# State pass of a hybrid decoder layer: where VectorE takes the next group's statistics, and where ScalarE norms its fourth run

**Profiler page.** How to read it: one execution, slowest core, us unless ns; L and a number is a source line. 1 busy time by engine, 2 the same in 40 slices (tenths; PEclk the granted TensorE clock), 3 DMA queues, 4 the chain that set the end, 5 groups by cost and what they waited for, 6 DMA issues and landing times.

```text
span 2626.2 us, 50874 instructions; the slowest of 8 cores (2618.2 to 2626.2 us)
## 1 busy us (share of the span) xinstructions
PE 2385.0 (91%) x14486; PEld 1177.1 (45%) x14486; DVE 1874.2 (71%) x3832; ACT 1527.8 (58%) x3289; POOL 1130.1 (43%) x1542
## 2 busy tenths in 40 slices
PE   1888879999999999999999994799999999999997
PEld 1334434444544544454545553344444444444443
DVE  3566647777777777777777774588787878778785
ACT  1666646666666676666666664365564646465462
POOL 2122044444443444344434442355554554645554
PEclk9898889999999999999999996899999999999999
DMA  9897222334421222110000025321112010211101
GB/s 177 161 157 142 64 88 40 58 59 77 77 47 28 50 49 43 32 41 33 32 18 34 33 73 171 105 81 65 65 41 73 33 73 28 79 34 64 49 33 49
DMA packets 75538, 174.38 MB, mean 66 GB/s; under 512 B 7465, under 2 KB 44841, under 8 KB 74578
## 3 DMA queue, kind: packets, MB, share of 16 engines
q1 hardware_dynamic: 48274, 128.10, 14.4%
q0 software_dynamic: 26992, 43.03, 12.7%
HBM read 180.03 MB, written 51.40 MB: 88 GB/s over the span
## 4 chain that ended last, share of the span: by engine, by line
PE 63%; DVE 14%; ACT 9%; issue 9%; DMA 2%; POOL 2%; DVEq 1%; ACTq 0%; another core or an unknown queue 0%; POOLq 0%; SPq 0%
PE bank L997 21%; PE bank L803 14%; PE bank L1009 12%; ACT P L1030 2%; DVE mrow L1557 2%; DVE bank L1552 2%; DMA w_ga<-w_ada 2%; DVE ya L1633 2%; ACT sq L1030 2%; PE bank L744 2%; ACT L1030 2%; PE bank L726 1%; PE bank L906 1%; PE bank L824 1%; DVE stats L1418 1%
## 5 line engine op out<-in xcount | busy, mean ns | idle before, releaser
L997 PE MATMUL bank<-h2T,w_up 128*128 128x512 bf16 x2816 | 613.5, 380 | 19.8 <-DVE acc L1749 13.9
L997 PEld LDWEIGHTS bank<-h2T,w_up 128*128 128x128 bf16 x2816 | 275.3, 98 | 356.1 <-issue 28.1
L1009 PE MATMUL bank<-w_down_sb,fbuf 128*128 128x512 bf16 x1408 | 307.6, 379 | 0.1
L1030 ACT ACTIVATE acc<-bank,cb,cw 128x512 f32<-128x512 f32 x352 | 272.9, 781 | 35.7 <-POOL fbuf L1966 34.0
L1746 DVE SCALAR_TENSOR_TENSOR acc<-bank,cw,acc 128x511 f32<-128x511 f32 x352 | 261.5, 743 | 43.9 <-ACT acc L1030 36.7
L1749 DVE SCALAR_TENSOR_TENSOR acc<-bank,cw,acc 128x510 f32<-128x510 f32 x352 | 263.4, 748 | 37.0 <-DVE acc L1746 0.5
L1826 POOL TENSOR_TENSOR rn<-mv,small 128x1 f32<-128x1 f32 x162 | 40.1, 247 | 525.2 <-DVE mv L1423 524.3
L1966 POOL TENSOR_TENSOR fbuf<-acc,acc 128x512 bf16<-128x512 f32 x176 | 223.9, 1272 | 31.0 <-ACT acc L1030 26.3
L1009 PEld LDWEIGHTS bank<-w_down_sb,fbuf 128*128 128x128 bf16 x1408 | 136.9, 98 | 161.4 <-issue 0.6
L1030 ACT ACTIVATE halo<-bank 128x2 f32<-128x2 f32 x352 | 60.4, 172 | 221.7 <-PE bank L997 160.6
L1552 DVE COPY_PREDICATED bank<-cst,bank 128x256 f32<-128x256 int32 x264 | 110.9, 420 | 109.8 <-PE bank L906 109.7
(11 more groups left out here) (251 smaller groups left out, 4796.5 us busy)
## 6 DMA issues: line engine op xcount, KB each, us to landing
xr<-x_main SPq DMA_DIRECT2D x33, 512.0 KB, 5.3
s_x<-xr SPq DMA_DIRECT2D x33, 512.0 KB, 3.8
xa<-s_x SPq DMA_DIRECT2D x33, 512.0 KB, 3.5
xb<-s_x SPq DMA_DIRECT2D x32, 512.0 KB, 3.4
out<-xb SPq DMA_DIRECT2D x32, 512.0 KB, 2.6
xr<-x_pre SPq DMA_DIRECT2D x31, 512.0 KB, 8.2
s_up<-w_up POOLq DMA_DIRECT2D x8, 1408.0 KB, 17.7
w_up<-s_up SPq DMA_DIRECT2D x11, 1024.0 KB, 9.7
```

The lines of the kernel that those rows point to most:

```text
L997: m = te.matmul(bk[:, :], lhsT=w_up[c // 4][:, kc, (c % 4) * 128:(c % 4 + 1) * 128], rhs=h2T[:, kc, :], start=(kc == 0), stop=(kc == KC - 1))
L1009: m = te.matmul(bk[:, :], lhsT=fbuf[:, kk, s * 128:(s + 1) * 128], rhs=w_down[:, kk, half * 512:(half + 1) * 512], start=(kk == 0), stop=( ...
L1030: ac.activation(out=out, in_=in_, func=func, **kw).then_inc(s.sem, s.up(*event))
```

**Timings so far.**

| what | value |
|---|---|
| time before, median of 3 runs | 2634.57 us (2630.47 to 2637.1) |
| the profiled execution's own time | 2627.74 us |
| span of its slowest core | 2626.2 us (cores: 2618.2 to 2626.2) |
| TensorE busy, share of the span | 91% |
| VectorE, ScalarE, GpSimd busy | 71%, 58%, 43% |
| 0 to 100 us from the page's slices | DMA at 0.9 or more, the first weights arrive |
| 200 to 300 us: TensorE, VectorE, ScalarE busy | 85.6, 66.3, 63.4 us of 100 |
| 200 to 300 us: granted TensorE clock | 0.88 of full speed |
| 500 to 560 us: TensorE busy | 58.1 us of 60, granted clock 1.00 |

**Computes.**

```python
h = layer_norm(x) * (1.0 + scale1) + shift1
proj = h @ w_in[l]
log_a = jax.nn.log_sigmoid(lra @ gla_w_lr[l] + gla_b_lr[l]) / GLA_TAU
...
# gla_chunked, along the sequence:
def step(state, inp):
    q_i, k_o, v_i, dec = inp
    o = jnp.einsum('bhik,bhkv->bhiv', q_i, state)
    state = state * dec[:, :, 0, :, None] + jnp.einsum('bhjk,bhjv->bhkv', k_o, v_i)
    return state, o
```

**Patch.** Two of the ordered lists are changed; no operation is added or removed. In VectorE's step the statistics of all four runs of the next group stand at the start, ahead of the first `z`; before, the third stood after the first sum `G` and the fourth after the fourth one, ahead of the third weights. In ScalarE's step the norm of the second run moves ahead of the third weights, and that of the fourth ahead of the fourth weights.

```diff
 ACT_PRE = [("lra", "g", 0), ("z", "g", 0), ("z", "g", 1), ("kT", "b", 0), ("kT", "b", 1), ("ln0", "b", 0), ("w", "g", 0), ("z", "g", 2), ("w", "g", 1), ("ln", "n", 0),
-           ("z", "g", 3), ("w", "g", 2), ("ln", "n", 1), ("ln", "n", 2), ("w", "g", 3), ("ln", "n", 3), ("xT", "n", 0), ("xT", "n", 2)]
+           ("z", "g", 3), ("ln", "n", 1), ("w", "g", 2), ("ln", "n", 2), ("ln", "n", 3), ("w", "g", 3), ("xT", "n", 0), ("xT", "n", 2)]
...
-DVE_PRE = [("ln0", "b", 0), ("ln", "n", 0), ("ln", "n", 1), ("z", "g", 0), ("z", "g", 1), ("w", "g", 0), ("G", "b", 0), ("ln", "n", 2), ("z", "g", 2), ("G", "b", 1), ("w", "g", 1),
-           ("G", "b", 2), ("z", "g", 3), ("G", "b", 3), ("ln", "n", 3), ("w", "g", 2), ("G", "b", 4), ("w", "g", 3), ("G", "b", 5),
+DVE_PRE = [("ln0", "b", 0), ("ln", "n", 0), ("ln", "n", 1), ("ln", "n", 2), ("ln", "n", 3), ("z", "g", 0), ("z", "g", 1), ("w", "g", 0), ("G", "b", 0),
+           ("z", "g", 2), ("G", "b", 1), ("w", "g", 1), ("G", "b", 2), ("z", "g", 3), ("G", "b", 3), ("w", "g", 2), ("G", "b", 4), ("w", "g", 3), ("G", "b", 5),
            ("xT", "n", 1), ("xT", "n", 3), ("G", "b", 6), ("G", "b", 7)]
```

**Outcome.** Change in run time: -0.69%.

The kernel took 2616.8 us (median of 4 runs, 2614.9 us the shortest) against 2635.8 us (also of 4): a ratio of 0.9931 with a 95% interval of 0.9911 to 0.9950. Executions in which one die was disturbed, with a lower clock on its cores, are left out of the ratios, and where a profile has such a die its steps are read on the other die's cores. On another chip the same pair gave 0.9937 (0.9922 to 0.9952): 2615.0 against 2631.0 us, means of the runs counted. The forecast was 2618 us, 2609 to 2629.

A forecast was written before the change was run, and what follows sets the result against it. In the state pass, the first 300 us, no single engine was taken as the limit. A 17.5 us gain less 2.7 us of scan delay, about 15 us, plus 2 us for the clock gave 2618 us, range 2609 to 2629.

The forecast's parts named there:

- The chain: State pass, step ends: transposes wait about 4.2 us each for VectorE's fourth statistics, GpSimd's small operations and ScalarE's norm.
- The bank that holds the gain back: Step end: norm 3.4 us earlier, not all arriving; third and fourth transposes need the bank freed by VectorE's sum.
- Seven steps of 2.5 us: State pass: each of seven steps becomes 2.5 us shorter, 17.5 us in all.
- 17.5 less 2.7: State pass: 17.5 us gained over seven steps, less 2.7 us of scan delay in three steps with three rows.
- A delay of 0.9 us in each step after three rows: Step start: two added sets of statistics delay the scan 0.9 us in each of three three-row steps, 2.7 us.
- The clock: Shorter idle before the transposes may keep TensorE's clock at its higher level: 0 to 8 us, 2 counted.
- What stands behind simply starts earlier: Stages behind the state pass: TensorE is busy at 99% and they simply start earlier.

**Why the prediction was right, and which of its terms were not.**

The main cause: the statistics of a group's fourth run stood late in VectorE's list, and TensorE's transposes waited for them through GpSimd and ScalarE. Moving them to the start of the step made the kernel 16 to 18 us faster (ratio 0.9931 on one chip, 0.9937 on another). The gain has two parts: the wait itself, and the slower clock at which TensorE worked after it. The state pass works in steps, one for each group of four runs; from its first low-rank product to TensorE's last product for `G` it took 269.0 us before and 253.9 us with the change (medians of the cores). With VectorE's list alone changed it took 255.4 us, and with only the fourth run's statistics moved 255.3 us; with ScalarE's list alone changed the kernel was slower, 1.0035 (1.0021 to 1.0048).

**The chain, right.** The forecast read a pause of some 4.2 us before the transposes as the price of the late fourth norm. At the ends of the second to the sixth step, on one core, that wait fell from 21.2 to 4.1 us.

**The bank that holds the gain back, right.** The forecast let only part of the earlier norm arrive, since the last transposes need a bank that VectorE frees after the last key weights. The wait for it is there, on one core 1.4 to 1.7 us in each of the third to the sixth step. With the freeing sum put ahead of the weights it was gone, and the second, third and sixth step, on which all cores agree after the change, took 92.0 instead of 94.5 us together.

**Seven steps of 2.5 us, too many and too much.** The forecast multiplied the gain of one step by seven. The last group has three runs and no fourth, so in the seventh step no fourth statistics could be moved: 26.76 us before, 26.75 after. At the end of the first step a wait for the norm of 3.6 to 9.8 us was left, by core. And in the five steps between, the wait by itself was worth less than 2.5 us. With the kernel before and twelve spare matmuls in TensorE's pause, which keep the wait but restore the clock, the second, third and sixth step took 100.7 us together, with the change 94.5: 2.1 us each. Over the whole pass that difference was 10.4 us on the same four cores (264.2 against 253.8), where the forecast had 17.5 less 2.7.

**A delay of 0.9 us in each step after three rows, right only where a bias came late.** Between steps VectorE adds up to three rows, each with a bias loaded from memory, and the forecast let the two added sets of statistics delay the scan behind them. Where the biases arrive in time the later scan delays nothing: with the third run's statistics back in their old place, so one set fewer ahead of the scan, the third step took 33.17 us, as with the whole change. Where the third bias comes late, each set costs its full 1.5 us: in the fourth step such cores needed 29.3 us or more plus the wait for the bias with the whole change, 27.8 us plus the wait with one set fewer. On one core VectorE sat idle 7.7 us for the bias, and ScalarE then waited 3.7 us for the scan's total. The fourth step took 33.2 to 37.1 us by core after the change. Its median fell by 1.2 us, where the sixth, after one row, fell by 4.0 us.

**The clock, the term that was mis-sized.** The forecast gave 2 us, of at most 8, to TensorE's clock. With the spare matmuls in the pause, and the norm as late as before, the 32 transposes took 1.95 instead of 3.57 us: they ran at the higher of the two clock levels (2.4 GHz) instead of the lower one (1.2 GHz). The median state pass of the same four cores took 264.2 instead of 271.1 us, and the kernel 2621.5 instead of 2631.7 us: 10 us of time, 7 to 14 by the interval. The clock did not cost all cores the same: before the change three of eight cores needed 37.8 to 37.9 us for the third step and the others 36.4 us; after it all needed 33.2 us. These three were the second to the fourth slowest of that execution, and in 17 of the 20 counted runs of the kernel before that the experiments were set against, the slowest core's granted clock lay below the median of its eight cores. That the slowest core sets the time can be why the clock is worth more in time than in the pass; this is argued, not shown. The Trainium skill, "TensorE: Matmul & The Clock Gate", section "HAM oscillation — how this bites in real kernels", describes a wait for DMA in every round of a loop, after which the next round starts at half the clock; here the wait is for the norm, and the trace agrees in the effect, with 3.57 against 1.95 us for the same transposes.

So the forecast, 2618 us against 2616.8 measured, was nearer than its terms, and that is in part luck, since their errors offset each other: the wait was put at 14.8 us and was worth 10 us in the pass and about 6 of 16 us in time; the clock was put at 2 us and was worth 7 us in the pass and about 10 in time. That the clock was worth a good deal more than 2 us is shown; which of the two parts is the larger is not, since pass and time disagree and the intervals of the two times (0.9947 to 0.9975 with the spare matmuls, 0.9922 to 0.9952 with the change) overlap a little. The split also holds for one order only, the clock restored first and the wait taken away then. The other order, the wait gone and the clock held low, was not tried.

**What stands behind simply starts earlier, right.** From TensorE's last product for `G` to the end it took 2296.5 us before and 2296.9 us after, medians of the cores. TensorE was not busy at 99% throughout there, as the forecast says: before the change it was at 96% from 400 to 1500 us and at 99% only from 1700 us on.

**What to carry to other kernels.**

Where engines hand work on at the end of a step, look for the operation whose inputs are there long before and which stands late only in its own engine's list. Moving it can cost nothing where it fills idle time elsewhere, but count the steps in which it exists, and look at what may stall in front of its new place. A repeated pause of TensorE has two prices, its length and the slower work after it; spare matmuls in the pause measure the second by itself. With eight cores the slowest sets the time, so look at a term that falls on some cores more than on others, like the clock here, core by core and not only by the median.

**What the hardware showed that was not expected.**

- The granted clock after a pause: 32 transposes took 3.57 us after a pause of 4.35 us, and 1.95 us when 2.75 us of matmuls filled most of the same stretch. Together such places were worth about 10 us of the kernel's time, 0.39% (0.25 to 0.53%). The length of the pause alone did not decide: before the change, at the end of step 2, a pause of 3.42 us was followed by transposes of 3.57 us on core 2 and of 1.95 us on core 3.
- On one kernel the cores differed: over 80 to 300 us before the change the granted clock was 0.87 on cores 1, 2 and 7, 0.89 on core 3 and 0.92 on cores 0, 4, 5 and 6.
- Storing one row's sum and loading the next bias of 2 KB into its buffer took very different times. The rows share two buffers, so the third row's bias is loaded only when the first row's sum has been stored. On core 2, ahead of step 4, from the first row's addition to the third's it was 3.4 us before (165.07 to 168.52 us, with no wait for the load) and 10.1 us after (157.99 to 168.12 us). The core's DMA engines were busy at 0.49 of their time from 165 to 175 us before, and at 1.01 by the same view from 158 to 170 us after. Whether the change itself brought the load into the busier stretch is not shown. Before the change such waits did not set the length of a step: step 5 took 32.6 us with a wait of 2.2 us (core 5) and of 6.2 us (core 6). After it they do.
